# Token tiles in x's dead low parts, the last two gates as concurrent row tiles, query and key units in two single PSUM banks

**Profiler page.** The page is one execution under the profiler, slowest core; times in us unless marked ns, Lnnn a source line. Parts: engine busy times, 40 slices in busy tenths (PEclk is TensorE's granted clock), DMA queues, the critical chain, the costliest instruction groups (busy, mean ns, idle before and its releaser), DMA issues.

```text
span 533.8 us, 10536 instructions; the slowest of 8 cores (529.3 to 533.8 us)
## 1 busy us (share of the span) xinstructions
PE 515.7 (97%) x3615; PEld 469.9 (88%) x3615; DVE 278.6 (52%) x547; ACT 268.3 (50%) x436; POOL 36.9 (7%) x51
## 2 busy tenths in 40 slices
PE   7999999999999999999999999999999999999995
PEld 6988798898897787888767999999999999999995
DVE  4879666877867869492324423011245555552112
ACT  4865489888798899732124213000135555553000
POOL 0286100000000111000000000000000000000000
PEclk9999999999999999999999999999999999999999
DMA  7934401011010596322344439899999999999892
GB/s 205 321 126 126 138 24 46 2 45 45 1 52 6 151 316 238 103 59 80 102 139 154 167 137 252 285 284 285 297 297 281 297 292 294 289 262 298 294 283 79
DMA packets 27236, 95.38 MB, mean 179 GB/s; under 512 B 3352, under 2 KB 4184, under 8 KB 27184
## 3 DMA queue, kind: packets, MB, share of 16 engines
q1 hardware_dynamic: 24480, 86.41, 52.3%
q0 software_dynamic: 2272, 7.43, 4.6%
q10 hardware_dynamic: 432, 0.87, 0.5%
HBM read 93.02 MB, written 1.71 MB: 177 GB/s over the span
## 4 chain that ended last, share of the span: by engine, by line
PE 70%; DVE 8%; ACT 7%; DMA 7%; issue 6%; DVEq 0%; ACTq 0%; SPq 0%
PE banks L707 38%; PE banks L507 7%; PE banks L509 7%; PE banks L508 7%; DMA w_raw<-in_w 6%; PE banks L829 3%; DVE rg_xc L1375 2%; DVE rg_mult L1500 2%; PE banks L530 1%; DMA x_raw<-in_x 1%; ACT rg_r L1066 1%; PE banks L852 1%; ACT rg_xc L1013 1%; DVE rg_i_b L1493 1%; DVE rg_mult L1470 1%
## 5 line engine op out<-in xcount | busy, mean ns | idle before, releaser
L707 PE MATMUL banks<-xn,w_raw 128*128 128x131 f32 x768 | 87.3, 275 | 0.9 <-DMA w_raw<-in_w 0.9
L707 PEld LDWEIGHTS banks<-xn,w_raw 128*128 128x128 f32 x768 | 86.9, 189 | 1.2 <-issue 1.1
L707 PE MATMUL banks<-xn_own,w_raw 128*128 128x131 f32 (+1 forms) x640 | 81.9, 279 | 1.0 <-DMA w_raw<-in_w 0.6
L707 PEld LDWEIGHTS banks<-xn_own,w_raw 128*128 128x128 f32 x640 | 77.6, 190 | 4.9 <-issue 3.7
L507 PE MATMUL banks<-x_hi,w_hi 128*128 128x348 f32 x192 | 63.3, 330 | 2.1 <-DVE x_lo L1324 2.1
L508 PE MATMUL banks<-x_lo,w_hi 128*128 128x348 f32 x192 | 62.7, 327 | 0.0
L509 PE MATMUL banks<-x_hi,w_lo 128*128 128x348 f32 x192 | 62.6, 326 | 0.0
L707 PE MATMUL banks<-ffn_act,w_raw 128*128 128x129 f32 x384 | 43.5, 275 | 0.5 <-DMA w_raw<-in_w 0.5
L707 PEld LDWEIGHTS banks<-ffn_act,w_raw 128*128 128x128 f32 x384 | 43.1, 191 | 0.8 <-issue 0.8
L507 PEld LDWEIGHTS banks<-x_hi,w_hi 128*128 128x128 f32 x192 | 36.8, 192 | 4.2 <-issue 3.5
L1375 DVE SCALAR_TENSOR_TENSOR rg_xc<-rg_ext,params,rg_xc 128x1044 f32<-128x1044 f32 x24 | 31.3, 1305 | 15.5 <-ACT rg_xc L1013 13.9
(11 more groups left out here) (295 smaller groups left out, 924.6 us busy)
## 6 DMA issues: line engine op xcount, KB each, us to landing
w_raw<-in_w SPq DMA_DIRECT2D x154, 512.0 KB, 5.8
x_raw<-in_x SPq DMA_DIRECT2D x7, 522.0 KB, 11.1
x_tokens<-in_x_tokens POOLq DMA_DIRECT2D x7, 512.0 KB, 7.0
w_raw<-in_w SPq DMA_DIRECT2D x2, 384.0 KB, 8.6
xn_own<-in_x_own ACTq DMA_DIRECT2D x1, 592.0 KB, 3.6
x_own<-in_x_own POOLq DMA_DIRECT2D x1, 592.0 KB, 3.9
x_raw<-in_x SPq DMA_DIRECT2D x3, 174.0 KB, 4.5
rg_gate_weights<-in_rg_gates POOLq DMA_DIRECT2D x8, 64.0 KB, 2.1
```

Source lines behind the costliest of these rows:

```text
L707: ins = mm(out, blk(raw[s], k, P), rhs(k), start=first and k == 0, stop=last and k == KB - 1)
```

**Starting point.**

| | before |
|---|---|
| median of 3 runs | 536.21 us |
| the profiled execution, its own time | 535.33 us |
| its span (slowest core, core 2) | 533.8 us |
| spans of the eight cores | 529.3 to 533.8 us |
| granted TensorE clock, by core | 0.987 to 0.999 |
| busy: TensorE, VectorE, ScalarE, GpSimd | 515.7, 278.6, 268.3, 36.9 us |
| chain that ended last: TensorE, VectorE, ScalarE, DMA, issue | 70%, 8%, 7%, 7%, 6% |

**Reference program.**

```python
def _layer(x, rg_buf, h0, S0, ffn_buf, pad_left, p):
    xn = _rmsnorm(x, p['norm1_g'])
    z = jnp.einsum('btd,de->bte', xn, p['w_in'])
    rg_x, rg_y, q, k, v, g_lr, g_out, m_a, m_b = jnp.split(z, split_points, axis=-1)
    xc, new_rg_buf = _causal_dwconv(rg_x, rg_buf, p['rg_conv_w'], p['rg_conv_b'])
    # _rglru: r, i = sigmoid of a block-diagonal product of xc; log_a = -8 r softplus(-lam);
    # h_t = a_t h_(t-1) + sqrt(1 - a_t^2) i_t xc_t
    h, hT = _rglru(xc, h0, p['rg_wa'], p['rg_ba'], p['rg_wx'], p['rg_bx'], p['rg_lambda'])
    ya = jnp.einsum('btc,cd->btd', h * jax.nn.gelu(rg_y), p['w_branch_a'])
    zg = jnp.einsum('btr,rk->btk', g_lr, p['gla_w_gate']) + p['gla_b_gate']
    log_alpha = jax.nn.log_sigmoid(zg) / GLA_TAU
    o, S_T = _gla(q * DK ** -0.5, k, v, log_alpha, S0, pad_left)     # gated linear attention, 4 heads
    o = rmsnorm(o) * p['gla_norm_g'] * jax.nn.silu(g_out)
    yb = jnp.einsum('btc,cd->btd', o, p['w_branch_b'])
    merged = jax.nn.sigmoid(m_a) * ya + jax.nn.sigmoid(m_b) * yb
    x = x + jnp.einsum('btd,de->bte', merged, p['w_out'])
    u = jnp.einsum('btd,df->btf', _rmsnorm(x, p['norm2_g']), p['w_ffn_up'])
    uc, new_ffn_buf = _causal_dwconv(u, ffn_buf, p['ffn_conv_w'], p['ffn_conv_b'])
    gate, val = jnp.split(uc, 2, axis=-1)
    return x + jnp.einsum('btf,fd->btd', jax.nn.gelu(gate) * val, p['w_ffn_down']), ...
```

**Patch.** Five of the seven token tiles (four before) are fetched by GpSimd as soon as the last main product is done, into columns of x's low part that the key products no longer read; each tile is now laid out as four blocks of 256 columns. The gates of blocks 6 and 7 are made by `gates` like those before them, as two row tiles into banks 0 to 2 and 3 to 5, where before each half was a step of its own in banks 3 to 5; `half_gate` is gone. Query and key units alternate between banks 6 and 7, with semaphores of their own, and their copies out of PSUM are all on VectorE. The order of the steps behind the last main product changes on TensorE, ScalarE and VectorE. Some small tiles move to other places. In the two stages that sum squares, VectorE's `add_square` comes ahead of the wait for the next unit.

```diff
 Y_AMONG = (2, 4, 6)
 KX_FIRST = 3
 
-TOKENS_FIRST = 4
+TOKENS_FIRST = 5
 
 SLOT = [u % RING for u in range(U_N)]
 PREV = [max((w for w in range(u) if SLOT[w] == SLOT[u]), default=None) for u in range(U_N)]
...
 
 
 NB = 3
-OWN_UNITS = (list(range(U_Q, U_V)) + list(range(U_GO, U_DN)))
+OWN_UNITS = (list(range(U_RGY, U_V)) + list(range(U_GO, U_DN)))
 OWN_NR = {u: i for i, u in enumerate(OWN_UNITS)}
 
 
...
         assert 4 * KB * L <= 4736 <= 8192 and 11872 + 4096 <= 4 * 4096
 
 
-        XT, XTL = at("x_tokens", K0, NPT * D), at("x_tokens_lo", K0, NPT * D, F32R)
+        def token_tiles(name, dt):
+
+            o = KB * 4 * T
+            rows = hd(at(name, X0 + o, KB * T, dt), KB)
+            at_block, at_column = (4, 4, 4, 0, 0), (2, 4, 6, 4, 6)
+            return [rows[:, b:b + 4, P * c:P * (c + 2)] for b, c in zip(at_block, at_column)] + [
+                hd(at(f"{name}{t}", K0 + 4 * D * t, D, dt), 4) for t in range(TOKENS_FIRST, NPT)]
+        XT, XTL = token_tiles("x_tokens", F32), token_tiles("x_tokens_lo", F32R)
         KDH, KDL = at("keys_decayed_hi", X0, NPT * QK, F32R), at("keys_decayed_lo", D0, NPT * QK, F32R)
         KX = [at(f"keys_x{c}", (KX01, KX23, R0 + 3 * TB)[min(c // 2, 2)] + 4 * QK * (c if c > 3 else c % 2), QK) for c in range(KB)]
-        GA = X0 + KB * QK * 4
+        GA = X0 + 4 * NPT * QK + 4 * H * QW
         GL = 4 * H * L
         ga = [at(n, GA + GL * i, H * L) for i, n in enumerate(
             ("gla_q", "gla_k", "gla_z_ke", "gla_g_qd", "gla_en_kd", "gla_bc", "gla_e", "gla_qs"))]
...
 
         def bank(u):
 
+            if u < U_RGY:
+                return (b6, b7)[(u - U_Q) % 2]
             return b7 if u == U_GO else banks[:, OWN_NR[u] % NB]
 
         def free(u):
 
-            return bank_free[OWN_NR[u] % NB]
+            return qk_free[(u - U_Q) % 2] if u < U_RGY else bank_free[OWN_NR[u] % NB]
 
         def freed(u):
-            return free(u), OWN_NR[u] // NB + 1
+            return free(u), (u - U_Q) // 2 + 1 if u < U_RGY else OWN_NR[u] // NB + 1
 
         @block.sync
         def _(sp):
...
                 pool.dma_start(gw[m % 2], I["rg_gates"][m]).then_inc(gw_loaded[m % 2], 16)
 
             def tokens_load(t):
-                pool.dma_start(blk(XT, t, D), I["x_tokens"][t]).then_inc(xt_loaded[t], 16)
+                pool.dma_start(XT[t], hd(I["x_tokens"][t], 4)).then_inc(xt_loaded[t], 16)
 
             gate_weights_load(0)
             pool.dma_start(O["rg_old"], I["rg_old"]).then_inc(stored, 16)
...
                 step(g.tensor_scalar(upto_r, later, -1.0, 1.0, ALU.mult, ALU.add))
             derived()
             low_rank_own()
-            for m in range(1, KB):
+            for m in range(1, KB - 1):
                 gate_weights_load(m)
 
-            pool.wait_ge(k_mm, NPT)
+            pool.wait_ge(rg_mm, KB)
             for t in range(TOKENS_FIRST):
                 tokens_load(t)
-            pool.wait_ge(gate_mm, 2 * KB - 2)
+            gate_weights_load(KB - 1)
+            pool.wait_ge(k_mm, NPT)
             for t in range(TOKENS_FIRST, NPT):
                 tokens_load(t)
 
...
                 gates_ready(m)
                 if m == KB - 3:
                     pe.wait_ge(g_done, NPT)
-                pe.wait_ge(ext_done, 2 * m + 6)
+                if m < KB - 2:
+                    pe.wait_ge(ext_done, 2 * m + 6)
                 pe.wait_ge(tr_done, 2 * m)
                 pe.wait_ge(ti_done, 2 * m)
                 for n in range(3):
...
                         ins = row_tile(out, m, h, n)
                         if n == 2:
                             ins.then_inc(gate_mm, 1)
-
-            def half_gate(m, h):
-
-                if h == 0:
-                    gates_ready(m)
-                pe.wait_ge(tr_done, 2 * m + h)
-                pe.wait_ge(ti_done, 2 * m + h)
-                for n in range(3):
-                    ins = row_tile(bB, m, h, n)
-                ins.then_inc(gate_mm, 1)
 
             def tokens(i):
                 return slice((NPT - 1 - i) * P, (NPT - i) * P)
...
 
             def zown():
 
-                pe.wait_ge(er_done, NPT)
-                pe.wait_ge(kd_done, NPT)
+                pe.wait_ge(*freed(U_K + 2))
+                pe.wait_ge(*freed(U_K + 3))
                 pe.wait_ge(glo_done, 4)
                 for h in range(H):
                     ins = mm((b6, b7)[h // 2][:, (h % 2) * L:(h % 2 + 1) * L], blk(wgs, h, DK), glo, start=True, stop=True)
...
                 s = SLOT[u]
                 pe.wait_ge(*loaded(u))
                 if out is None:
-                    if OWN_NR[u] >= NB:
+                    if u < U_RGY:
+                        if u >= U_Q + 2:
+                            pe.wait_ge(*freed(u - 2))
+                    elif OWN_NR[u] >= NB:
                         pe.wait_ge(bank_free[OWN_NR[u] % NB], OWN_NR[u] // NB)
                     out = bank(u)[:, 0:n]
                 for k in range(KB):
...
             carry(NPT - 2)
             keys(NPT - 1, range(KB // 2))
             suffix(NPT - 1)
+            gates(KB - 2)
             keys(NPT - 1, range(KB // 2, KB))
-            half_gate(KB - 2, 0)
 
             pe.wait_ge(xn_done, 4)
+            pe.wait_ge(er_done, NPT)
             q(0)
+            pe.wait_ge(kd_done, NPT)
             q(1)
-            half_gate(KB - 2, 1)
             q(2)
             q(3)
             key(0)
-            half_gate(KB - 1, 0)
             key(1)
+            gates(KB - 1)
             key(2)
-            zown()
-            half_gate(KB - 1, 1)
             key(3)
 
             def y(j):
                 unit(U_RGY + j, xn_w, W)
 
             def kx_step(c, t):
-                return split_mm(banks[:, 3 + c % 3], XTH[t][:, c * P:(c + 1) * P], XTL[:, t * D + c * P:t * D + (c + 1) * P],
+                return split_mm(banks[:, 3 + c % 3], XTH[t][:, c * P:(c + 1) * P], XTL[t][:, c // 2, c % 2 * P:(c % 2 + 1) * P],
                                 blk(KDH, t, QK), blk(KDL, t, QK), t == 0, t == NPT - 1)
 
             def kx_first():
 
-                pe.wait_ge(ti_done, 2 * KB)
-                pe.wait_ge(tr_done, 2 * KB)
+                pe.wait_ge(ti_done, 2 * KB - 1)
+                pe.wait_ge(tr_done, 2 * KB - 1)
                 n = 0
                 for t in range(NPT):
 
...
                         ins = kx_step(c, t)
                         if t == NPT - 1:
                             ins.then_inc(kx_mm, 1)
+                    if t == 0:
+                        zown()
                     if t in Y_AMONG:
+                        if n == 0:
+                            pe.wait_ge(ti_done, 2 * KB)
+                            pe.wait_ge(tr_done, 2 * KB)
                         y(n)
                         n += 1
 
...
                 for k in range(KB):
                     a(blk(XN, k, L), blk(XN, k, L), ACT.Identity, scale=par("g1", k)).then_inc(xg_done, 1)
 
-            def q_copy(h):
-                act.wait_ge(*done(U_Q + h))
-                a(q_t[:, h * L + L_W:(h + 1) * L], bank(U_Q + h)[:, 0:W], ACT.Copy).then_inc(free(U_Q + h), 1)
-
             def tokens_hi(t):
                 act.wait_ge(xt_loaded[t], 16)
+                act.wait_ge(k_mm, NPT)
                 if t == NPT - 1:
 
                     act.wait_ge(gate_mm, 2 * KB - 2)
                     act.wait_ge(ix_done, KB - 1)
-                a(XTH[t], blk(XT, t, D), ACT.Copy).then_inc(xth_done, 1)
+                a(hd(XTH[t], 4), XT[t], ACT.Copy).then_inc(xth_done, 1)
 
             def row_half(h):
                 return slice(h * P // 2, (h + 1) * P // 2)
...
 
                 act.wait_ge(gate_mm, 2 * m + 1 + h)
                 act.wait_ge(w_done, m)
-                b, r = (bA if m < KB - 2 and h == 0 else bB), row_half(h)
+                b, r = (bA, bB)[h], row_half(h)
                 a(view3(rt[r]), b[r], ACT.Tanh, scale=0.5, bias=d(0, m)[r]).then_inc(tr_done, 1)
 
             def ti_half(m, h):
...
             conv_start(KB - 1)
             decay(NPT - 1)
             decay_exps(KB - 3)
+            tr_half(KB - 2, 0)
             ti_half(KB - 2, 0)
-            tr_half(KB - 2, 0)
+            ti_half(KB - 2, 1)
+            tr_half(KB - 2, 1)
             act.preload_act_table_set(LN_EXP)
             root(KB - 3)
-            act.wait_ge(k_mm, NPT)
-            q_copy(0)
-            q_copy(1)
             act.preload_act_table_set(TANH_EXP)
-            ti_half(KB - 2, 1)
-            tr_half(KB - 2, 1)
-            q_copy(2)
+            tokens_hi(0)
+            tokens_hi(1)
             decay_tanh(KB - 2)
             decay_exps(KB - 2)
-            q_copy(3)
-            tokens_hi(0)
+            ti_half(KB - 1, 1)
+            tr_half(KB - 1, 1)
             ti_half(KB - 1, 0)
             tr_half(KB - 1, 0)
-            tokens_hi(1)
-            tokens_hi(2)
-            ti_half(KB - 1, 1)
-            tr_half(KB - 1, 1)
-            for t in range(3, NPT):
+            for t in range(2, NPT):
```

(61 more changed lines are left out.)

**Estimate beforehand.** The prediction took ScalarE's first keys copy, hanging on VectorE's block 6 scan, as the limit: 0.1 us later there, 0.3 us earlier at the end, net 536.0 us, 8 times in 10 between 534.4 and 537.2 us.

**Outcome.** Run time went up by 3.2%.

The changed kernel takes 553.15 us (median of 6 runs, the lowest 552.32) where the kernel before takes 536.19 us in the same session; the ratio of the runs compared is 1.0317, 95% interval 1.0284 to 1.035.

A forecast was written before the change was run, and what follows sets the result against it.

The forecast's parts named there:

- The step that failed: Behind the last main product: two 2.03 us gates replace four half gates of about 2.02 us, roughly 4 us off TensorE's queue.
- the first late product of keys and tokens: Started at 224.50 us before; TensorE alone would reach it about 3.5 us earlier, but it was forecast at about 224.6.
- a chain as the limit: VectorE's block 6 scan, ScalarE's decay passes, first keys copy: not shortened, so 3.5 us of TensorE's gain become waiting.
- The second query unit's wait for PSUM bank 7: Behind the last main product, TensorE's second query unit waits until VectorE has emptied bank 7, an estimated 1.8 us.
- ScalarE's decay pass of block 6: Block 5's scan ends later behind block 6's gate halves, moving this pass from 192.56 to about 194.4 us.
- the sum moved ahead of the last unit: At the kernel's end, the sum at 527.52 us moves ahead of the last unit, worth about 0.3 us.
- The rival to the slow side: Added VectorE copies delay block 6's scan by 2 us instead of half: 537.6 us; slower by over 0.2% had chance 0.20.

**Why the prediction was wrong.**

The prediction was 536.0 us, no change within 0.2%, in a range of 534.4 to 537.2 us; the kernel takes 553.15 us.

**The main cause: TensorE's granted clock falls to 0.81 for about 160 us, on at least one pair of cores in every run of the changed kernel** (10 of 10 counted runs in two sessions, none of 27 of the kernel before). In one execution the cores that fell took 547.2 to 550.7 us, and those that did not 531.2 to 533.7 us. In the mean that is 16.6 us, nearly the whole loss (17.0 us, 553.15 less 536.19).

**The step that failed** is the one that took TensorE's time out of the queue and priced only that: four half gates of about 2 us (steps that use half of the array's rows) become two gates of 2.03 us, so "the change takes roughly 4 us out of TensorE's queue". The size was right, but those 8 us ran on half of the array's rows between full units, and with them gone the stage is heavier for TensorE. The prediction had no term for the clock; the 0.987 to 0.999 of the kernel before were taken as given. That the half gates are what counts is shown by putting them back with all else as changed: 543.07 us, no fall in 4 runs, beside 553.28 us and a fall in 5 of 5 for the changed kernel on the same chip. That it is load and not order is shown by the changed kernel with the query, key and y units streaming zeros in the same order (on its profiled core single waits differ by up to 1.2 us): no pair fell in 9 runs, 536.66 us, on that same chip. The Trainium skill, in TensorE: Matmul & The Clock Gate (Part 1: The HAM clock gate), describes a peak-current limiter that takes the clock of a whole die to 13/16 and that does not trip on all-zero operands; the runs agree on the level (0.81) and on the zeros. They differ on the extent: in the profiled run one pair of each die fell while the other pair stayed at full, and the measurement decides.

**What did not bring it by itself.** A wait of TensorE and a restart were the rival: on a core that does not fall the changed kernel has new waits of 1.6, 1.7 and 3.1 us. On the fallen core 5 only the first of them occurs. With the half gates put back that wait was still there (1.67 us), and the one of 3.1 us too, and no run fell. A wait of 2.18 us in front of the first late product of keys and tokens, put into the kernel before, brought no fall in 4 runs (540.29 us). Nor is it one row of five units: with 2 us of half-array products between two of them the fall still came in 4 of 4 runs, near 216 us in the profile where the changed kernel fell near 188 us, and with the gates made half by half it came in 4 of 5, near 235 us in the profile. In both profiles the relief went with a later fall. Of the changes to the order of TensorE's work in the changed kernel, only the four half gates put back kept it off in all runs. The kernel before with one half gate moved behind the fourth query unit fell in one run of nine (560.71 us), which suggests that it is not far from a fall itself.

**What held.** The prediction named a chain as the limit: the first late product of keys and tokens needs a PSUM bank that ScalarE's first copy of the keys empties, and that copy hangs on a VectorE scan. This chain is there. On a core that did not fall, TensorE is ready for the first late product about 2.9 us earlier than before (3.5 predicted), and then waits 3.10 us for that copy (a wait of about 3.5 us predicted); it starts 0.25 us later than before (0.1 predicted). The second query unit's wait for PSUM bank 7 costs 1.6 us (1.8 predicted), ScalarE's decay pass of block 6 comes 1.94 us later (1.8), and the sum moved ahead of the last unit gains 0.4 us at the end (0.3). The gain would have been eaten with the clock at full, too.

**A second size that was missed.** Behind the 3.10 us wait the clock stands at half for some microseconds on several cores; on one of them the next 21 products took 2.7 us longer. That goes with the runs without a fall, which come out at 1.0024 (with zero data) and 1.0052 (with bank 7 freed earlier) of the kernel before, about 1.3 and 2.8 us longer where 0.2 us shorter was forecast. The prediction had no term for this restart.

**The rival to the slow side** that the prediction priced, the added copies on VectorE holding up block 6's scan by 2 us, did not happen: the scan came 0.6 us later, as forecast.

What stays open: why these pairs and not others; which of the stage's products weigh most; whether fewer than four half gates would do, since one group of half-array products did not (on a chip without the changed kernel beside it); and whether any lighter 2 us between the units would do as well. Whether the later place of the fall or the chip makes fallen runs 5 us longer with one break in the row (557 to 559 against 552 to 554 us) was not separated.

**What to carry to other kernels.**

Before closing a stage of cheap-looking half-array steps up into dense ones on all eight cores, ask what the granted clock will do: 4 us saved in TensorE's queue cost 17 us of clock here. Read the clock of every core in every run, not only the slowest one's page, since cores of one execution that differ by 3% with the same program point at the clock at once. And follow the chain behind the stage first: here the saved time ended in a wait of 3.1 us, so there was nothing to win.

**What the runs showed of the hardware.**

- In the runs counted here the clock fell to 0.81 by pairs of cores, (0, 1), (2, 3), (4, 5) or (6, 7), one to three of them in an execution, and not by dies.
- Once fallen, it stayed so for about 160 us: 187 to 347 us in the changed kernel, 215 to 376 us with one group of half-array products added, and 234 to 394 us with the gates half by half, through stages of quite different density, and then came back while dense weight units ran on; they did not bring it down again in those executions.
- At 0.81 a weight unit of 128x131 products took 2.32 us instead of 1.95, a gate in two row tiles 2.44 instead of 2.03.
- Behind a wait of 3.10 us the clock stood at half (0.50) for some 6 us on one core; behind one of 3.11 us it was at full on another core of the same execution.
- On one chip all 14 counted falls, in four kernels, were on the pair (4, 5); on another the changed kernel fell on 12 of 20 pairs in five runs. No kernel that fell is known to have run on both, so whether chips differ in this is not shown.
